# Expert weights read in 16 KB runs per partition, another order of experts over the passes, gathers issued earlier

### What does this kernel compute?

```python
h = silu(x_e @ w_gate[e]) * (x_e @ w_up[e])    # x_e: the tokens of expert e; 1024 x 512, fp32
y_e = h @ w_down[e]                            # 512 x 1024, fp32
out[t] = sum over the two experts e of token t: gate[t, e] * y_e[t]
```

### Which lines change?

It does three things. The rows of an expert's matrix go to the partitions as `(p k)`: partition p holds 8 (gate, up) or 4 (down) rows that follow each other, one run of 16 KB. To match, the transposes take every 8th (every 4th) column. The seats 0, 1 come first, then 4 to 15, then 2, 3, with the sets changed to 2, 3, 3, 2, 2 passes; the first row of each seat is computed accordingly by four more small VectorE instructions. And the gather for pass q + 2 is issued when the rows of pass q are turned, in the order of the turnings, no longer at fixed places between the stores.

```diff
-OWNER = [r for r in range(N_EXP) for _ in range(PARTS[r])]
+OWNER = [r for r in [0, 1] + list(range(4, N_EXP)) + [2, 3] for _ in range(PARTS[r])]
...
-SETS = ((0, 1), (2, 3), (4, 5, 6), (7, 8, 9), (10, 11))
+SETS = ((0, 1), (2, 3, 4), (5, 6, 7), (8, 9), (10, 11))
...
-                src = A[names[j]][0][bass.ds(expert, 1)].rearrange("o (k p) c -> p (o k) c", p=P)
+                src = A[names[j]][0][bass.ds(expert, 1)].rearrange("o (p k) c -> p (o k) c", p=P)
...
             def turn_x(rows):
+                columns = rows.rearrange("t (p k) -> t k p", k=KC)
                 for k in range(KC):
-                    mm = nc.tensor.transpose(ps[:, k // 4, k % 4 * P:(k % 4 + 1) * P], rows[:, k * P:(k + 1) * P], ident)
+                    mm = nc.tensor.transpose(ps[:, k // 4, k % 4 * P:(k % 4 + 1) * P], columns[:, k], ident)
...
             def turn_h(rows):
+                columns = rows.rearrange("t (p k) -> t k p", k=4)
                 for k in range(4):
-                    mm = nc.tensor.transpose(ps[:, 4, k * P:(k + 1) * P], rows[:, k * P:(k + 1) * P], ident)
+                    mm = nc.tensor.transpose(ps[:, 4, k * P:(k + 1) * P], columns[:, k], ident)
...
+                link(v.tensor_scalar(e_twelve, e_place, 4.0, -40.0, ALU.is_ge, ALU.mult))
+                link(v.tensor_scalar(e_four, e_place, 2.0, 32.0, ALU.is_ge, ALU.mult))
+                link(v.tensor_tensor(e_four, e_four, e_twelve, ALU.add))
+                link(v.tensor_tensor(e_base, e_base, e_four, ALU.add))
...
-            for p in range(N_PASS):
-                if p + 4 < N_PASS:
-                    pool.wait_ge(x_turned, p + 3)
-                    gather(p + 4)
-                pool.wait_ge(act_y, p + 1)
-                pool.wait_ge(dve_y, p + 1)
-                pool.dma_start(y_d[p * P:(p + 1) * P, :], y_exp[p % 2]).then_inc(y_stored[p % 2], 16)
+            def gather_behind(q):
+                if q + 2 < N_PASS:
+                    pool.wait_ge(x_turned, q + 1)
+                    gather(q + 2)
+
+            for few in SETS:
+                after = NEXT_SET[few]
+                for x, p in enumerate(few):
+                    if x < len(after):
+                        gather_behind(after[x])
+                    pool.wait_ge(act_y, p + 1)
+                    pool.wait_ge(dve_y, p + 1)
+                    pool.dma_start(y_d[p * P:(p + 1) * P, :], y_exp[p % 2]).then_inc(y_stored[p % 2], 16)
+                for p in after[len(few):]:
+                    gather_behind(p)
```

More of the change, by code:

```diff
@@ L987, in _ @@
                     for j, name in enumerate(names):
-                        src = A[name][0][bass.ds((b + N_EXP - 1) % N_EXP, 1)].rearrange("o (k p) c -> p (o k) c", p=P)
+                        src = A[name][0][bass.ds((b + N_EXP - 1) % N_EXP, 1)].rearrange("o (p k) c -> p (o k) c", p=P)
                         sp.dma_start(ring_w[j].rearrange("p (k c) -> p k c", k=src.shape[1]), src).then_inc(over["w"], 16)
```

### What does the profiler show before the change?

The page is one execution under the profiler, slowest core; times in us unless marked ns, Lnnn a source line. Parts: engine busy times, 40 slices in busy tenths (PEclk is TensorE's granted clock), DMA queues, the critical chain, the costliest instruction groups (busy, mean ns, idle before and its releaser), DMA issues.

```text
span 1316.1 us, 16005 instructions
## 1 busy us (share of the span) xinstructions
PE 1262.1 (96%) x6395; PEld 776.4 (59%) x6395; DVE 338.1 (26%) x1001; ACT 228.4 (17%) x550; POOL 103.4 (8%) x170
## 2 busy tenths in 40 slices
PE   7999999999989999999999999999998999999976
PEld 5777667778766667767677777444544443323322
DVE  2130001301076874223101102445411110202106
ACT  1000100000157874324100001001001010000002
POOL 1000001002040003030000000000300000000021
PEclk9999999999999999999999999999999999999998
DMA  9983233451222005653380300810569999999954
GB/s 264 125 152 68 86 123 106 121 117 56 98 74 64 1 1 178 178 154 103 114 228 0 128 1 0 297 75 17 176 199 358 325 323 366 377 358 396 398 223 168
DMA packets 127713, 217.13 MB, mean 165 GB/s; under 512 B 19360, under 2 KB 67424, under 8 KB 127477
## 3 DMA queue, kind: packets, MB, share of 16 engines
q1 hardware_dynamic: 113750, 179.78, 40.8%
q0 software_dynamic: 13888, 36.31, 10.9%
HBM read 192.28 MB, written 22.17 MB: 163 GB/s over the span
## 4 chain that ended last, share of the span: by engine, by line
PE 87%; DMA 4%; DVE 4%; issue 1%; ACT 1%; SPq 1%; POOL 0%; DVEq 0%; ACTq 0%; POOLq 0%
PE ps L1006 31%; PE ps L1454 11%; PE ps L633 10%; PE ps L1311 7%; PE ps L1463 6%; PE ps L1060 5%; PE ps L1141 3%; PE ps L1176 3%; PE ps L1152 3%; DMA arena<-expert_w_down_dram 1%; PE ps L1097 1%; PE ps L1246 1%; DMA arena<-c_neg_dram 1%; DMA arena<-c_pick_dram 1%; DMA arena<-x_d,arena 1%
## 5 line engine op out<-in xcount | busy, mean ns | idle before, releaser
L1006 PE MATMUL ps<-arena 128*128 128x288 f32 x1696 | 416.3, 408 | 1.1 <-DVE arena L2017 0.5
L1006 PEld LDWEIGHTS ps<-arena 128*128 128x128 f32 x1696 | 322.8, 191 | 92.0 <-issue 1.2
L1454 PE MATMUL ps<-arena 128*32 128x512 f32 (+2 forms) x896 | 169.0, 595 | 1.8 <-DVE arena L2301 1.8
L633 PE MATMUL ps<-arena 128*128 128x512 f32 (+3 forms) x456 | 151.0, 542 | 1.9 <-DVE arena L2263 1.7
L1454 PEld LDWEIGHTS ps<-arena 128*32 128x32 f32 (+2 forms) x896 | 58.7, 130 | 108.3 <-issue 108.3
L633 PEld LDWEIGHTS ps<-arena 128*128 128x128 f32 (+1 forms) x456 | 67.0, 172 | 81.7 <-issue 78.2
L1311 PE MATMUL ps<-arena 128*128 128x288 f32 x384 | 99.0, 408 | 0.0
L1463 PE MATMUL ps<-arena 128*32 128x512 f32 (+2 forms) x448 | 87.8, 613 | 3.5 <-DMA arena<-expert_w_down_dram 2.3
L1311 PEld LDWEIGHTS ps<-arena 128*128 128x128 f32 x384 | 70.5, 190 | 20.0 <-issue 2.8
L1060 PE MATMUL ps<-arena 128*128 128x384 f32 (+1 forms) x192 | 63.9, 494 | 0.0
L1463 PEld LDWEIGHTS ps<-arena 128*32 128x32 f32 (+2 forms) x448 | 29.7, 132 | 54.5 <-issue 51.4
(11 more groups left out here) (266 smaller groups left out, 852.4 us busy)
## 6 DMA issues: line engine op xcount, KB each, us to landing
arena<-expert_w_gate_dram SPq DMA_DIRECT2D x16, 2048.0 KB, 12.4
arena<-expert_w_up_dram SPq DMA_DIRECT2D x16, 2048.0 KB, 14.0
arena<-expert_w_down_dram SPq DMA_DIRECT2D x16, 2048.0 KB, 13.8
arena<-w_in_dram SPq DMA_DIRECT2D x7, 1536.0 KB, 7.6
arena<-w_in_dram SPq DMA_DIRECT2D x10, 1024.0 KB, 13.1
y_d<-arena POOLq DMA_DIRECT2D x12, 512.0 KB, 8.0
arena<-x_prompt_dram SPq DMA_DIRECT2D x8, 512.0 KB, 8.9
arena<-w_in_dram SPq DMA_DIRECT2D x2, 2048.0 KB, 33.4
```

The costliest lines, as they stand in the source:

```text
L633: return lambda k: nc.tensor.matmul(product_rows(n, i, h)[:, 0:w], lhs(k)[:, i * P:i * P + m], rhs(k, h), start=(k == 0), stop=(k == chunk ...
L1006: mm = nc.tensor.matmul(bank(n, b)[:, 0:HALF], lhs(k), rhs[:, k, b * HALF:(b + 1) * HALF], start=(k == 0), stop=(k == chunks - 1))
L1454: mm = nc.tensor.matmul(ps[rows, up_bank(p, j), :], xgT[p % 3][:, k, rows], matrix(r, j)[:, k, :], start=(k == 0), stop=(k == KC - 1))
```

### How long did it take before?

| what | before |
|---|---|
| median of 3 runs | 1315.29 us (1315.14 to 1317.05) |
| the profiled execution: its time, its span | 1317.77 us, 1316.1 us |
| TensorE busy over the span | 1262.1 us (96%) |
| first turning of gathered rows starts | 988.73 us |
| last product of the last pass ends | 1270.9 us |
| granted TensorE clock, mean | 0.989 |
| an up or gate product of one pass, in the chain | 7.0 us |
| DMA rate in 1040 to 1160 us, by stretches of 20 us | 350, 299, 372, 368, 367, 342 GB/s |
| DMA rate in 1160 to 1260 us, likewise | 382, 402, 391, 394, 408 GB/s |
| DMA share in 1160 to 1260 us | 1.02 to 1.05 |

### What happened to the run time?

New time over old: 0.9951, so close to no change.

The changed kernel takes 1312.3 us (median of 14 runs) against 1316.92 us for the kernel before in the same comparison: a ratio of 0.9951 with a 95% interval of 0.9937 to 0.9966. The ratio is not the quotient of the two medians, which is 0.9965 and lies inside the interval. The profiled execution of the changed kernel has a span of 1311.0 us (before: 1316.1 us).

The account below looks back on a forecast made before the run. TensorE was taken to set the time where the change acts, with DMA close behind. From 1315.3 us, 8.9 us of removed stalls (5.1 gather, 3.8 down matrix) less 3 us given back made 1309.4 us; predicted 1309, range 1300 to 1321 us.

Parts of the forecast that it names:

- the gather that came late: Gather of the fourth set's last rows, issued behind a store: 3.3 us TensorE idle plus slower clock; removing it saves 5.1 us.
- The wait for a down matrix in the last set: Last set, 12 loads for two passes: TensorE idles 2.3 us, next product slow; 6 loads there would save 3.8 us.
- The give-back in the fourth set: Fourth set, now 12 loads for two passes: late down matrices cost about 3 us with 16 KB runs, 11 us at old rate.
- following the loads through the ring of eight buffers: Estimate of fourth-set stall from loads at about 6 us each: 11 us at old rate, about 3 us if 5% faster.
- The strided transposes: Transposes reading every 8th or 4th column: no cost in the likeliest case, out of 20.7 us on TensorE's path.
- The strongest way to the other side: Strided reads double the 20.7 us of transposes: about 1327 us, at half that 1318; slower by over 0.2% overall 0.21.

### Why was the prediction right?

The forecast was 1309 us with 1300 to 1321; measured were 1312.3 us, with a ratio of 0.9951 to the kernel before. The forecast gain was 6.3 us from 1315.3 us. The measured ratio is worth 6.4 us; the medians lie 4.6 us apart (1316.92 and 1312.3 us), and the stage of the experts became 6.9 us shorter in the profiles. The total is partly luck: the mechanism of the largest term was right, but a cost that was forecast did not come, one that was left out did, and the order of experts was credited with what the faster loads did.

The change shortens the kernel because two stalls of TensorE go, one for a gather and one for a down matrix. The first goes by issuing the gathers behind the turnings. The second goes by reading the weights in runs of 16 KB.

- **The main cause: the gather that came late.** In the kernel before, the gather for the tenth pass was issued only behind the store of an earlier pass; TensorE idled 3.3 us for it and ran slow after it, which the prediction put at 5.1 us. It was right: comparing the stretch between the same products (1084.41 to 1156.86 us before; 1084.94 to 1152.80 with the changed kernel in the old order), 72.5 us became 67.9, with about 0.3 us of dearer transposes in it, so the stall was worth 4.9 us. With the gathers put back alone in the changed kernel, TensorE idled 4.6 us for the rows of the eighth pass, the stage grew from 275.3 to 282.3 us and the median was 1318.15 us, ratio 1.0011 (0.9988 to 1.0033) to the kernel before: no gain is left.
- **The wait for a down matrix in the last set** was put at 3.8 us and measured 3.2 us: the set took 47.8 us, and 44.7 us without the wait, although 0.2 us of dearer transposes had come in. The term was too large because 0.8 of the 2.3 us of idle time stay: TensorE then waits there for VectorE. The prediction said that the wait would go because the last set now has 6 loads and not 12. That is one way, but not what the gain hangs on. With the new order and the short runs the last set did not wait, and the wait came back larger in the fourth set. With the old order put back into the changed kernel, and 12 loads last, no set waited for a load; the kernel took 1310.88 us (changed: 1312.3). The 16 KB runs remove this wait without moving it to another set, and with them the order has nothing left to do.
- **The give-back in the fourth set**, which has the 12 loads for two passes in the new order, was put at 3 us with long runs (11 us with short ones). It was 0 with long runs: TensorE does not wait for a load at all. With nothing but the runs changed the loads came about 7% faster (414 to 431 GB/s against 394 to 405), more than the 5% assumed. With the short runs put back alone, the fourth set lost 8.3 us and the kernel took 1318.73 us. So following the loads through the ring of eight buffers, at an assumed 6 us each, had the right place, and its 11 us were some 30% too much.
- **The strided transposes** were put at nothing in the likeliest case. They cost about 1.0 us: the weight load of one transpose takes 194 to 208 ns in place of 141 to 143, and 0.11 us of that a pass shows on TensorE's path in the passes where TensorE waits for nothing. The strongest way to the other side, that they double, did not happen. It was also priced unevenly: doubling the 20.7 us of all transposes adds 20.7 us and not the 18 us of the forecast, which is nearer to what stands in the chain, 0.87 and 0.59 us for each of twelve passes, 17.5 us. The Trainium skill, in "SBUF — State Buffer" (section "Door 1: The DMA port swizzle", its note on lines of 16 bytes), says that accesses which each go to a new line pay a penalty, which steps of 32 and of 16 bytes do here; the traces agree in direction, with 36 to 48% on the weight load, nearly all of it hidden.

The sum as measured: 4.9 for the gather and 3.2 for the down matrix, less 1.0 for the transposes and 0.3 that the new order itself adds to the stage (275.3 against 275.0 us), is 6.8 us, where the profiles show 6.9. The forecast's 8.9 less 3 came out near this because a give-back that did not come stood in for costs that were left out and for a second wait sized a little too large. The first of these is luck.

What the prediction did not see is that the three parts are not independent. Long runs alone, with the old order and gathers, took 1318.23 us, ratio 1.0006: the wait at the end is gone, but the late gather took 13.28 us and not 9.50, so that TensorE idled 6.9 us and not 3.3. Early gathers alone took 1313.47 us (0.9971), with part of the gain paid back in a longer wait for loads in the last set. The two together carry the whole gain (1310.88 us, 0.996). The order adds nothing to them. Beside short runs and early gathers it costs: 1.0015 (0.9997 to 1.0034) with it, 0.9971 (0.9949 to 0.9994) without.

### What carries over to other kernels?

Where the DMA engines are full and TensorE only just keeps busy, look for the small transfer that something waits for (here 0.5 MB of gathered rows between 2 MB loads) and issue it as soon as its buffer is free, never behind a store that it has nothing to do with. Long runs per partition raised the rate of the large loads here, and the small transfers beside them took longer, so do both changes together. When several parts are changed at once, undo each by itself: the part that looks like the cure (the order of experts) may be the one that does nothing.

### What did the runs show of the hardware that was not expected?

- **Small transfers get slower beside large packets.** Median time from issue to landing in 985 to 1270 us of the profiles: gathers 9.0 us before and 12.7 us in the changed kernel, stores of 512 KB 8.3 and 11.0 us. With nothing but the runs different (old order and new gathers in both kernels): 8.4 and 10.7 us for gathers, 7.5 and 10.6 us for stores. The Trainium skill, in "DMA: Bandwidth & Descriptors" (section "Queues, rings and completion order"), says that an engine takes turns between its queues packet by packet, a packet there being several descriptors. That would fit, as one run of 16 KB keeps an engine for 611 ns here and one of 2 KB for 84 ns; that it is the cause was not tested by itself.
- **The issue of a load is held when it has many pieces.** In the new order with short runs, loads of 1,024 runs took SyncE 0.37 to 8.0 us to issue; those of 128 runs took 0.33 us throughout. What the issue waits for is not shown.
- **A short idle costs TensorE more than its length.** After 3.3, 4.6 and 6.9 us of idle the next eight transposes took 1.57, 1.97 and 1.97 us in place of 0.87 to 1.09, and the product behind them 8.15, 8.73 and 7.70 us in place of 7.0; the granted clock in 1140 to 1160 us of the kernel before was 0.91, in 1100 to 1120 us of the one with the gathers put back 0.83: part of each stretch ran at 1.2 GHz in place of 2.4. The slowing did not grow with the idle time: the product behind the longest idle was slowed least.
